# Experts' two-block groups: the bias of slabs 1 to 5 as a ScalarE write into PSUM instead of a product on TensorE

## The chip, the cores and the metric

One core of one Trainium2 chip runs the whole kernel. The metric is the device time of one execution in microseconds; three runs of the kernel before gave 2327.54, 2337.54 and 2335.89 us, median 2335.89.

## What is computed

One transformer layer for 1024 tokens of width 1024: modulation, norms, attention and a short convolution come first (about the first 700 us), then a mixture of 32 experts, of which each token uses four. Only the experts matter here:

```python
logits = jnp.einsum('td,de->te', hf, w_router) + b_router
top_logits, top_idx = lax.top_k(logits, TOP_K)          # TOP_K = 4, 32 experts

def expert_block(args):                                  # xe: the rows of one expert
    xe, e = args
    gu = xe @ w_gate_up[e] + b_gate_up[e]                # 1024 x 2048
    gate, up = jnp.split(gu, 2, axis=-1)
    gate = jnp.minimum(gate, SWIGLU_LIMIT)
    up = jnp.clip(up, -SWIGLU_LIMIT, SWIGLU_LIMIT)
    act = gate * jax.nn.sigmoid(SWIGLU_ALPHA * gate) * (up + 1)
    return act @ w_down[e] + b_down[e]                   # 1024 x 1024
```

## The kernel before, in words

`expert_block` (from line 1577) walks over groups of rows, expert after expert. A group is one block of 128 rows, or two blocks: 128 rows and up to 64 more. Which of the two a group is, is read at run time from a table; PE, ACT and DVE each hold both bodies and branch. SP (which issues the weight loads) has one body for both kinds.

A group computes six **slabs** of 512 output columns: slabs 0 to 3 are gate, up, gate, up, and slabs 4 and 5 the columns of the down projection. Each slab sums over 1024 rows of weights in two **halves**, so a group has 12 halves, numbered n = 0 to 11 (the list `HALVES`): slab j = 0 has halves 0 and 1, slab 1 halves 2 and 3, and so on; slabs 4 and 5 share halves 8 to 11 alternately. Slab j accumulates in PSUM bank 2·(j mod 3) for block 0 and the bank after it for block 1.

A half of weights is 1 MB. SP loads it into a ring of six raw buffers (`load`, line 1731; it waits in `vacated` until DVE has used up the buffer). ACT rounds it (`split` on ACT, line 1887, two instructions), DVE subtracts to get the low part (`split` on DVE, line 2013, two instructions), into four slots that come free as PE consumes them. ACT and DVE run three halves ahead of PE (`LEAD = 3`): at step n of its body an engine does the work of the group that is due, then `split(g, n + 3)`. So a group's halves 0 to 2 are split at the end of the group before.

PE (`half`, from line 2147) does for each 128 rows of weights three products for block 0 (high by high, high by low, low by high; line 2188) and two for block 1, whose 128 stationary columns hold 64 high and 64 low rows side by side. Block 1's two 64-row results are added up later by ACT and DVE (`gate_rows`, `up_rows`, `y_rows`, `both_halves`).

The **bias** is one more product per slab and block (line 2170), a 0/1 matrix `pick` that selects expert e from `bhl`, where all experts' biases lie in a high and a low part:

```python
mm = nc.tensor.matmul(to[0:ROWS[b], :], pick[:, 0:ROWS[b]], bhl[:, at:at + SL], start=False, stop=last)
```

`bhl` is made once at the start of the stage: the biases land in buffers 4 and 5 of the raw ring, are split by ACT and DVE (lines 1978, 1981 and 2105), and only when DVE has finished may SP load half 4 of the first group (`sp.wait_ge(bhl_ok, 2)` ahead of its loop).

A slab's first product overwrites its bank, after `vacated` (PE's, line 2145 on) has waited until the bank's last reader is done.

Of the kernel before, what the change touches and what calls it, by code (L numbers as in the profile page):

```python
# [6 lines left out]
ALU = mybir.AluOpType  # L7
# [1569 lines left out]
def expert_block(nc, s, a, out):  # L1577
# [17 lines left out]
    with ExitStack() as ctx:  # L1595
# [27 lines left out]
        two = sb("d_two", [1, 1], I32)  # L1623
        spare = sb("d_spare", [P, 1], F32)
        colf, coli = sb("d_colf", [P, E], F32), sb("d_coli", [P, E], I32)
        turned_x = psum[:, 6:8, :].rearrange("p a (k n) -> p (a k) n", n=P)
# [9 lines left out]
        xt_mm, xthi_ok, xt_ok = ([sem(f"d_{n}{b}") for b in range(2)] for n in ("xt_mm", "xthi_ok", "xt_ok"))  # L1636
        gu_mm, sg_ok, up_ok, act_ok = (sem("d_" + n) for n in ("gu_mm", "sg_ok", "up_ok", "act_ok"))
        gate_low, up_low, y_low = (sem("d_" + n) for n in ("gate_low", "up_low", "y_low"))
        gate_sum, up_sum, y_sum = (sem("d_" + n) for n in ("gate_sum", "up_sum", "y_sum"))
# [5 lines left out]
        def consumed(n, q):  # L1645
            return sum(counted(m, r) for m in range(n + 1) for r in range(2) if (m, r) <= (n, q))

        PER_GROUP = consumed(NH - 1, 1)
        RAW_CRED, UP_CRED, Y_CRED, DN_CRED = 2 * NRAW, 4, 2 * DN, 2 * DN
        ST_CRED = 16  # L1650
        W_CRED = PER_GROUP - consumed(NH - NW - 1, 1)

# [26 lines left out]
        def groups_ahead(eng, body):  # L1679
# [7 lines left out]
            eng.reg_mov(start, 0)  # L1687
            eng.reg_load(end, s.table[0:1, 0, 1:2])
            eng.reg_load(two_at, s.table[0:1, 1, 0:1])
            with eng.Fori(0, E) as e:  # L1690
                with eng.Fori(start, end) as g:
                    with eng.If(g + 1 > eng.snap(two_at)):
                        body(e, g, 2, read_next)
                    with eng.Else():
                        body(e, g, 1, read_next)
                eng.reg_mov(start, end)
                eng.reg_mov(end, next_end)
                eng.reg_mov(two_at, next_two)

        def slot_row(eng, e, gs, g, b):  # L1700
# [12 lines left out]
        with nc.Block() as block:  # L1713
            @block.sync
            def _(sp):
# [21 lines left out]
                def body(e, gs, g, blocks):  # L1737
                    with sp.If(g > 0):
                        for n in range(4):
                            load(e, g, n)  # L1740
                    for n in range(4, NH):
                        load(e, g, n)

                sp.sem_inc(wlo_ok, RAW_CRED)
# [5 lines left out]
                sp.wait_ge(bhl_ok, 2)  # L1750
                groups(sp, body, wants_two=False)
                g = total(sp)
# [126 lines left out]
            def _(act):  # L1879
# [46 lines left out]
                def turned(g, i, b, sh):  # L1926
# [4 lines left out]
                    else:  # L1931
                        nc.scalar.activation(at2[:, 4 * i:4 * i + 4, 0:HB],
                                             turned_x[:, KH:KT, 0:HB], ACT.Copy).then_inc(athi_ok, sh)

                def body(e, g, blocks, read_next):
                    sh = 2 // blocks
                    if blocks == 2:
                        xt_two(g + 1)
                    else:
                        act.sem_inc(xthi_ok[1], 2)  # L1940
                        for copied in (gate_low, up_low):
                            act.sem_inc(copied, 2)
                    for n in range(NH):
# [13 lines left out]
                        if n == 5:  # L1957
                            read_next(e)
                        if n == 10:
                            xt(g + 2)  # L1960
# [12 lines left out]
                nc.scalar.activation(sg[0][:, 0:1], s.eps[:, :], ACT.Gelu_apprx_sigmoid).then_inc(bhi_ok, 1)  # L1973
                act.sem_inc(y_ok, Y_CRED)
                split(0, 0)
                split(0, 1)
# [143 lines left out]
            def _(pe):  # L2120
# [34 lines left out]
                def half(g, n, b, sh, blocks):  # L2155

                    j, h = HALVES[n]
                    to = psum[:, 2 * (j % 3) + b, :]
                    if h == 0:
                        vacated(g, j, b, sh)  # L2160
# [4 lines left out]
                    def bias(last):  # L2165

                        at = (j % 2) * F + (j // 2) * SL if j < GU else 2 * F + (j - GU) * SL
                        if b == 0 and j < 2:
                            pe.wait_ge(bhl_ok, j + 1)
                        mm = nc.tensor.matmul(to[0:ROWS[b], :], pick[:, 0:ROWS[b]], bhl[:, at:at + SL], start=False, stop=last)  # L2170
                        if j == GU + DN - 1 and b == blocks - 1:
                            mm.then_inc(pick_free, 1)
                        return mm

                    closes = h == 1 and j == 0 and b == 0
                    if h == 1 and not closes:
                        bias(False)
# [6 lines left out]
                    for k in range(KH):  # L2184
                        if b == 0 and k % 2 == 0:
                            pe.wait_ge(wlo_ok, RAW_CRED + 2 * NH * g + 2 * n + k // 2 + 1)
                        for q, (m_, w_) in enumerate(products):
                            mm = nc.tensor.matmul(to, m_[:, KH * h + k, :], w_[n % NW][:, k, :],  # L2188
                                                  start=(h == 0 and k == 0 and q == 0),
                                                  stop=(h == 1 and k == KH - 1 and q == len(products) - 1 and not closes))  # L2190
                        if b == blocks - 1 and k % 2 == 1 and counted(n, k // 2):
# [7 lines left out]
                def body(e, gs, g, blocks):  # L2199
# [9 lines left out]
                    for n in range(2, NH):  # L2209
# [9 lines left out]
                        for b in range(blocks):  # L2219
                            half(g, n, b, sh, blocks)  # L2220

                xt(0, 1)
                groups(pe, body)
# [48 lines left out]
```

## Time and profile before

| | |
|---|---|
| three runs | 2327.54, 2335.89, 2337.54 us |
| median | 2335.89 us |
| span of the profiled execution | 2333.4 us |
| groups in the experts' stage | 36, of which 12 have two blocks |
| their order on PE's timeline | 1 of two blocks, 6 of one, 3 of two, 4 of one, 3 of two, 1 of one, 1 of two, 6 of one, 2 of two, 1 of one, 1 of two, 3 of one, 1 of two, 3 of one |
| distance of their starts on PE | one block 35.9 to 37.8 us; two blocks 60.0 to 60.8 us, the first 68.9 us |
| experts' stage on PE, first to last product | 716.1 to 2318.9 us |
| DMA, mean over the span | 250 GB/s |

The profile is of one execution. It gives that execution's span, from its first to its last instruction; no time of that same execution with what lies around the span is given, and the median of the runs is 2.5 us above the span. In the views, PE is TensorE's matmuls and PEld its weight loads, DVE is VectorE, ACT ScalarE, POOL GpSimd, SP SyncE; an engine's name with q is its instruction queue. A timeline or list of instructions gives the start, the duration, the engine, the line, the operation and out<-in by the program's names; a bracket tells how long the engine was idle before and what ended that. Matmul durations overlap, so the pace of PE is read from the distance of two starts.

### The profile page before, as it was taken

Reading aid. Unit: us, or ns where it says so; the run is one execution under the profiler, and the core shown is the slowest. Engines: PE = TensorE matmul, PEld = TensorE weight load, DVE = VectorE, ACT = ScalarE, POOL = GpSimd, SP = SyncE. Lnnn points to the kernel's source line nnn. Section 1 sums busy time; section 2 is a strip of 40 time slices with the busy share of each in tenths; the row PEclk is TensorE's granted clock in tenths of the full one; section 3 lists DMA queues with packets and bytes.
Section 4 is the critical chain, followed back from the end, with each engine's and each line's share of the span. In section 5 each row is a group of like instructions: output and inputs, shape, how many; then the busy total and the mean of one; then the engine's idle time right before and its main releaser. Section 6 shows DMA issues by size and latency. Waiting matters only on the chain.

```text
span 2333.4 us, 36927 instructions
## 1 busy us (share of the span) xinstructions
PE 2204.2 (94%) x10506; PEld 1822.6 (78%) x10507; DVE 1749.8 (75%) x2141; ACT 1297.3 (56%) x1739; POOL 867.0 (37%) x791
## 2 busy tenths in 40 slices
PE   5999997888967999999999999999999999999997
PEld 4778885776756788888888888888888888888886
DVE  5683422776766799977689877787999778799797
ACT  4332212674225577755567755566777556576575
POOL 2262004893235243532224322242344422244251
PEclk9999997999988999999999999999999999999998
DMA  7234205873337899977689967697999868799695
GB/s 259 90 114 149 59 8 141 249 204 116 109 100 261 276 367 372 379 284 238 224 299 375 366 221 236 228 331 258 382 378 375 300 218 296 256 346 382 227 372 168
DMA packets 295170, 583.98 MB, mean 250 GB/s; under 512 B 23936, under 2 KB 45456, under 8 KB 293008
## 3 DMA queue, kind: packets, MB, share of 16 engines
q1 hardware_dynamic: 267456, 510.07, 61.3%
q0 software_dynamic: 26608, 69.07, 10.7%
q10 hardware_dynamic: 1056, 4.19, 0.5%
q8 instruction: 28, 0.46, 0.1%
q14 instruction: 22, 0.18, 0.0%
HBM read 544.79 MB, written 44.24 MB: 252 GB/s over the span
## 4 chain that ended last, share of the span: by engine, by line
PE 68%; issue 1%; DMA 0%; DVE 0%; DVEq 0%; ACT 0%; POOL 0%; ACTq 0%; POOLq 0%
PE psum L2188 62%; PE psum L2170 3%; PE psum L2128 2%; PE psum L2138 2%; DMA d_xg<-xn_d,d_entry 0%; DMA d_entry<-list_d 0%; DVE d_wlo L2013 0%; DVEq L1713 0%; POOL d_spare L1801 0%; ACT d_whi L1887 0%; DVE d_bhl L2105 0%; DVE d_raw L2112 0%; DVE d_xtlo L1992 0%; DVE d_xt L1999 0%; ACT d_xthi L1894 0%
## 5 line engine op out<-in xcount | busy, mean ns | idle before, releaser
L2013 DVE TENSOR_TENSOR d_wlo<-d_raw,d_whi 128x1024 fp32r<-128x1024 f32 x578 | 675.4, 1219 | 118.6 <-ACT d_whi L1887 117.2
L1887 ACT ACTIVATE d_whi<-d_raw 128x1024 fp32r<-128x1024 f32 x578 | 578.8, 1054 | 110.1 <-PE psum L2188 96.3
L2188 PE MATMUL psum<-d_whi,d_xthi 128*128 128x512 f32 x1152 | 454.6, 395 | 5.0 <-issue 5.0
L2188 PE MATMUL psum<-d_whi,d_xtlo 128*128 128x512 f32 x1152 | 449.5, 390 | 0.0
L2188 PE MATMUL psum<-d_wlo,d_xthi 128*128 128x512 f32 x1152 | 449.5, 390 | 0.0
L1790 POOL DMA_INDIRECT out_dram<-d_yst,d_dest x49 | 158.7, 3239 | 719.7 <-DVE d_yst L2060 666.2
L2013 DVE TENSOR_TENSOR d_wlo<-slab,d_whi 128x1024 fp32r<-128x1024 f32 x292 | 343.6, 1218 | 14.0 <-ACT d_whi L1887 12.9
L1887 ACT ACTIVATE d_whi<-slab 128x1024 fp32r<-128x1024 f32 x292 | 292.4, 1054 | 6.7 <-PE psum L2188 6.4
L2188 PEld LDWEIGHTS psum<-d_whi,d_xthi 128*128 128x128 f32 x1152 | 217.1, 188 | 50.4 <-issue 6.9
L2188 PEld LDWEIGHTS psum<-d_whi,d_xtlo 128*128 128x128 f32 x1152 | 216.8, 188 | 45.9
L2188 PEld LDWEIGHTS psum<-d_wlo,d_xthi 128*128 128x128 f32 x1152 | 217.1, 188 | 43.4
L2188 PE MATMUL psum<-d_whi,d_athi 128*128 128x512 f32 x576 | 227.7, 395 | 0.0
L2188 PE MATMUL psum<-d_whi,d_atlo 128*128 128x512 f32 x576 | 224.6, 390 | 0.0
L2188 PE MATMUL psum<-d_wlo,d_athi 128*128 128x512 f32 x576 | 224.4, 390 | 0.0
L2188 PE MATMUL psum<-d_whi,d_xt 128*128 128x512 f32 x384 | 149.7, 390 | 0.2 <-DVE d_xt L1999 0.2
L2188 PE MATMUL psum<-d_wlo,d_xt 128*128 128x512 f32 x384 | 149.7, 390 | 0.0
L1929 ACT ACTIVATE d_athi<-psum 128x512 fp32r<-128x512 f32 x72 | 43.1, 599 | 189.3 <-PE psum L2138 189.3
L1781 POOL DMA_INDIRECT d_rowt<-topw_d,d_entry x72 | 126.7, 1760 | 22.6 <-issue 21.6
L2188 PEld LDWEIGHTS psum<-d_whi,d_atlo 128*128 128x128 f32 x576 | 108.1, 188 | 23.1
L2188 PEld LDWEIGHTS psum<-d_wlo,d_athi 128*128 128x128 f32 x576 | 108.3, 188 | 21.5
L2188 PEld LDWEIGHTS psum<-d_whi,d_athi 128*128 128x128 f32 x576 | 108.4, 188 | 20.1
L2170 PE MATMUL psum<-d_bhl,d_pick 128*128 128x512 f32 (+1 forms) x288 | 115.9, 402 | 2.4 <-DVE d_pick L2066 2.4
(347 smaller groups left out, 3976.2 us busy)
## 6 DMA issues: line engine op xcount, KB each, us to landing
slab<-in_w_gate_up_dram SPq DMA_DIRECT2D x144, 1024.0 KB, 7.5
d_raw<-in_w_gate_up_dram SPq DMA_DIRECT2D x144, 1024.0 KB, 8.1
d_raw<-in_w_down_dram SPq DMA_DIRECT2D x144, 1024.0 KB, 7.2
b_wp<-in_w_ada_dram POOLq DMA_DIRECT2D x16, 1024.0 KB, 8.3
slab<-in_w_in_dram SPq DMA_DIRECT2D x12, 1024.0 KB, 5.4
a_xin<-in_x_dram ACTq DMA_DIRECT2D x2, 2048.0 KB, 14.6
slab<-in_w_ada_dram SPq DMA_DIRECT2D x4, 1024.0 KB, 13.9
v_d<-a_vst POOLq DMA_DIRECT2D x16, 256.0 KB, 2.3
```

What stands on the lines that cost most here:

```text
L1781: pool.indirect_dma_start(out=rowt[b][:, :], out_offset=None, in_=s.topw_d[:, :], in_offset=bass.IndirectOffsetOnAxis(ap=entry[b][:, 2:3], ...
L1790: pool.indirect_dma_start(out=s.out, out_offset=bass.IndirectOffsetOnAxis(ap=dest[b][:, :], axis=0), in_=yst[b][:, :], in_offset=None, com ...
L1887: nc.scalar.activation(whi[n % NW][:, part, :], raw[n % NRAW][:, part, :], ACT.Copy).then_inc(whi_ok, 1)
L1929: nc.scalar.activation(athi[:, 4 * i:4 * i + 4, :].rearrange("p k n -> p (k n)"), psum[:, 6, :], ACT.Copy).then_inc(athi_ok, sh)
L2013: nc.vector.tensor_tensor(wlo[n % NW][:, part, :], raw[n % NRAW][:, part, :], whi[n % NW][:, part, :].bitcast(F32), ALU.subtract).then_inc ...
L2128: mm = nc.tensor.transpose(turned_x[:, k, :], xg[b][:, k * P:(k + 1) * P], s.ident[:, :])
L2138: mm = nc.tensor.transpose(psum[:, 6 + b, t * P:(t + 1) * P], act_t[b][:, t * P:(t + 1) * P], s.ident[:, :])
L2170: mm = nc.tensor.matmul(to[0:ROWS[b], :], pick[:, 0:ROWS[b]], bhl[:, at:at + SL], start=False, stop=last)
L2188: mm = nc.tensor.matmul(to, m_[:, KH * h + k, :], w_[n % NW][:, k, :], start=(h == 0 and k == 0 and q == 0), stop=(h == 1 and k == KH - 1 ...
```

## The change

In two-block groups, slabs 1 to 5 get no bias product. Instead SP loads the expert's bias row once per two-block group to all 128 partitions (`d_bias_rows`, 128x3072 fp32: one load of 1024 KB and one of 512 KB), ACT copies 512 columns of it into each block's bank before the slab's products begin (`bias_first`; for block 1 half of it, since that block's two halves are added up later; 1 is added for the up slabs, as `bhl` has it), and PE's first product of the slab accumulates onto that. Slab 0 keeps its two bias products, and one-block groups keep all six. PE waits for ACT's `preset` where it waited in `vacated`; ACT takes over that wait for slabs 1, 2 and 4. SP gets the two bodies that the other engines have. Six matmuls ahead of PE's loop write the six banks once.

```diff
+        bias_rows = sb("d_bias_rows", [P, 2 * F + D], F32)
+        BIAS_STEP = {0: 1, 1: 2, 3: 3, 5: 4, 7: 5}
+        PRE_CRED, PRE = 1, 2 * (GU + DN - 1)
...
                     for n in range(4, NH):
+                        if n == NRAW:
+                            bias(e, g, blocks)
                         load(e, g, n)
+
+                def bias(e, g, blocks):
+                    sp.wait_ge(preset, PRE_CRED + PRE * g)
+                    if blocks == 1:
+                        sp.sem_inc(bias_in, 32)
+                        return
+                    for cols, src in ((slice(0, 2 * F), a["b_gate_up"][0]), (slice(2 * F, 2 * F + D), a["b_down"][0])):
+                        sp.dma_start(bias_rows[:, cols], src[bass.ds(e, 1), :].broadcast_to([P, cols.stop - cols.start])
+                                     ).then_inc(bias_in, 16)
...
-                groups(sp, body, wants_two=False)
+                groups(sp, body)
...
+                def bias_first(g, j):
+
+                    if j == 1:
+                        act.wait_ge(bias_in, 32 * (g + 1))
+                    if j in (1, 2):
+                        act.wait_ge(y_ok, 2 * DN * g + 2 * j)
+                    if j == 4:
+                        act.wait_ge(up_ok, UP_CRED + pair_count(g, 0, 1, 1))
+                    one = 1.0 if j < GU and j % 2 else 0.0
+                    for b, share in enumerate((1.0, 0.5)):
+                        nc.scalar.activation(psum[:, 2 * (j % 3) + b, :], bias_rows[:, bias_at(j):bias_at(j) + SL],
+                                             ACT.Copy, bias=one * share, scale=share).then_inc(preset, 1)
...
+                        if blocks == 2 and n in BIAS_STEP:
+                            bias_first(g, BIAS_STEP[n])
...
-                    if h == 0:
+                    loaded = blocks == 2 and j > 0
+                    if h == 0 and loaded:
+                        pe.wait_ge(preset, PRE_CRED + PRE * g + 2 * (j - 1) + b + 1)
+                    elif h == 0:
                         vacated(g, j, b, sh)
...
-                    if h == 1 and not closes:
+                    if h == 1 and not closes and not loaded:
                         bias(False)
...
-                                                  start=(h == 0 and k == 0 and q == 0),
+                                                  start=(h == 0 and k == 0 and q == 0 and not loaded),
...
+                for bank in range(2 * 3):
+                    nc.tensor.matmul(psum[:, bank, :], s.ident[:, :], s.gate2[:, 0:SL], start=True, stop=True)
                 xt(0, 1)
                 groups(pe, body)
```

**ACT, the start of the two-block body.** `d_xt` is block 1's turned input, `d_whi` the rounded weights of half 3 (both its instructions) and then of half 4. Before:

```order
L1900 ACTIVATE d_xt<-psum 128x8x64
L1883 ISA
L1658 ISA
L1887 ACTIVATE d_whi<-d_raw 128x1024
L1662 ISA
L1887 ACTIVATE d_whi<-d_raw 128x1024
L1658 ISA
L1887 ACTIVATE d_whi<-d_raw 128x1024
```

Now:

```order
L1919 ACTIVATE d_xt<-psum 128x8x64
L1957 REGISTER_ALU
L1959 ISA
L1964 ACTIVATE psum<-d_bias_rows 128x512 x2
L1902 ISA
L1662 ISA
L1906 ACTIVATE d_whi<-d_raw 128x1024
L1666 ISA
L1906 ACTIVATE d_whi<-d_raw 128x1024
L1959 REGISTER_ALU
L1964 ACTIVATE psum<-d_bias_rows 128x512 x2
```

The first pair of bias writes, with its waits for the bias load and for the bank (L1957, L1959), now stands ahead of half 3's split, the second pair ahead of half 4's.

**SP, the loads of halves 5 and 6 in a group's body.** Before:

```order
L1731 DMA d_raw<-in_w_gate_up_dram 128x4x512
L1720 REGISTER_ALU
L1731 ISA
L1731 DMA slab<-in_w_gate_up_dram 128x4x512
```

Now, in the two-block body:

```order
L1739 DMA d_raw<-in_w_gate_up_dram 128x4x512
L1755 ISA
L1760 ISA
L1760 DMA d_bias_rows<-in_b_gate_up_dram 128x2048
L1760 ISA
L1760 DMA d_bias_rows<-in_b_down_dram 128x1024
L1728 REGISTER_ALU
L1739 ISA
L1739 DMA slab<-in_w_gate_up_dram 128x4x512
```

The two bias loads stand behind the load of half 5 and ahead of that of half 6.

**PE, block 0 at the border of halves 2 and 3 (slab 1) in the two-block body.** Before:

```order
L2188 MATMUL psum<-d_wlo,d_xt 128x512
L2170 MATMUL psum<-d_bhl,d_pick 128x512
L2186 REGISTER_ALU
L2188 MATMUL psum<-d_whi,d_xthi 128x512
L2188 MATMUL psum<-d_wlo,d_xthi 128x512
```

Now:

```order
L2227 MATMUL psum<-d_wlo,d_xt 128x512
L2225 REGISTER_ALU
L2227 MATMUL psum<-d_whi,d_xthi 128x512
L2227 MATMUL psum<-d_wlo,d_xthi 128x512
```

The bias product between the two halves is gone; block 1's, twelve products later, is gone in the same way.

## Rows read from the trace of the kernel before

**Rows 1.** Windows: us, then each engine's busy time, granted clock, DMA share, GB/s.

```profile
core 0: us, PE busy (x) PEld busy (x) DVE busy (x) ACT busy (x) POOL busy (x), PEclk, DMA share, GB/s
...
778.00:790.00 12.00, 6.97 (x23) 5.31 (x22) 7.14 (x9) 3.77 (x5) 4.45 (x5) 0.72 0.73 189
823.00:966.00 143.00, 143.00 (x662) 118.06 (x662) 135.49 (x141) 107.15 (x120) 63.63 (x60) 1.00 1.03 372
1003.00:1064.00 61.00, 61.00 (x288) 50.49 (x287) 43.37 (x50) 32.12 (x41) 18.19 (x15) 1.00 0.72 250
```

**Rows 2.** Groups of instructions, shapes apart: the bias products.

```profile
L2170 PE MATMUL psum<-d_bhl,d_pick 128*128 128x512 f32 x216 | 87.3, 404 | 2.4 <-DVE d_pick L2066 2.4
...
L2170 PE MATMUL psum<-d_bhl,d_pick 128*64 128x512 f32 x72 | 28.6, 397 | 0.0
```

**Rows 3.** The chain that ended last, start and us, in the first group.

```profile
734.12 0.23 PE psum L2170
...
779.98 5.03 issue
```

**Rows 4.** ACT's timeline in the two-block group from 1003 us.

```profile
1003.64 0.60 ACT L1900 ACTIVATE d_xt<-psum 128x512 fp32r<-128x512 f32 x1 [2.41 <-PE psum L2128]
1004.13 2.00 ACT L1887 ACTIVATE d_whi<-d_raw 128x1024 fp32r<-128x1024 f32 x2
1010.16 2.01 ACT L1887 ACTIVATE d_whi<-d_raw 128x1024 fp32r<-128x1024 f32 x2 [4.04 <-PE psum L2188]
...
1022.67 0.60 ACT L1912 ACTIVATE d_up_two<-psum 64x512 f32<-64x512 f32 x1 [3.77 <-PE psum L2188]
...
1053.05 1.09 ACT L1894 ACTIVATE d_xthi<-psum 128x512 fp32r<-128x512 f32 x2 [2.66 <-PE psum L2128]
```

**Rows 5.** PE's timeline there: the first products of halves 2 and 3.

```profile
1012.93 0.39 PE L2188 MATMUL psum<-d_whi,d_xthi 128*128 128x512 f32 x1
...
1017.69 0.39 PE L2188 MATMUL psum<-d_whi,d_xthi 128*128 128x512 f32 x1
```

**Rows 6.** SP's timeline: the loads of that group's halves 5 and 6.

```profile
994.85 0.37 SPq L1731 DMA_DIRECT2D d_raw<-in_w_gate_up_dram  x1
...
997.72 0.37 SPq L1731 DMA_DIRECT2D slab<-in_w_gate_up_dram  x1
```

**Rows 7.** DMA issues by tensor: KB each, median us to landing, 966 to 1012 us.

```profile
d_raw<-in_w_gate_up_dram SPq DMA_DIRECT2D x4, 1024.0 KB, 9.4
```

**Rows 8.** ACT's timeline in the first group.

```profile
720.47 2.00 ACT L1887 ACTIVATE d_whi<-d_raw 128x1024 fp32r<-128x1024 f32 x2
732.82 2.01 ACT L1887 ACTIVATE d_whi<-d_raw 128x1024 fp32r<-128x1024 f32 x2 [10.36 <-DMA d_raw<-in_w_gate_up_dram]
...
744.19 2.01 ACT L1887 ACTIVATE d_whi<-d_raw 128x1024 fp32r<-128x1024 f32 x2 [0.49 <-DMA d_raw<-in_w_down_dram]
```

**Rows 9.** SP's timeline in the first group: the loads of halves 4 and 5.

```profile
727.60 1.06 SPq L1731 DMA_DIRECT2D d_raw<-in_w_gate_up_dram  x2
```

**Rows 10.** PE's timeline: half 2 of the first group; the start of the second group.

```profile
729.42 0.39 PE L2188 MATMUL psum<-d_whi,d_xthi 128*128 128x512 f32 x1
...
785.01 0.79 PE L2188 MATMUL psum<-d_whi,d_xthi 128*128 128x512 f32 x1 [5.03 <-issue]
...
788.99 0.40 PE L2188 MATMUL psum<-d_whi,d_xthi 128*128 128x512 f32 x1
```

**Rows 11.** DMA issues as in group 7: whole span, then 724 to 760 us.

```profile
slab<-in_w_in_dram SPq DMA_DIRECT2D x12, 1024.0 KB, 5.4
...
d_raw<-in_w_down_dram SPq DMA_DIRECT2D x4, 1024.0 KB, 13.3
```

**Rows 12.** Timelines: fp32 matmuls at 545 us; PE's and ACT's start in the stage.

```profile
545.71 5.37 PE L1460 MATMUL psum<-modacc,ones_all 128*128 128x512 f32 x8 [0.99 <-PEq L769]
...
701.38 1.28 ACT L1973 ACT_TABLE_LOAD   x1 [11.14 <-PEq L1084]
...
711.06 1.97 PE L2128 MATMUL psum<-ident,d_xg 128*128 128x128 f32 x8 [20.74 <-DMA d_xg<-xn_d,d_entry]
```

**Rows 13.** What SP's queue waited for, whole span: us in total, times, longest.

```profile
SPq L1731 <- DVE d_wlo L2013: 1204.9, 391, 8.5
```

More of the change, by code:

```diff
@@ L1637, in expert_block @@
         gu_mm, sg_ok, up_ok, act_ok = (sem("d_" + n) for n in ("gu_mm", "sg_ok", "up_ok", "act_ok"))
+        bias_in, preset = sem("d_bias_in"), sem("d_preset")
         gate_low, up_low, y_low = (sem("d_" + n) for n in ("gate_low", "up_low", "y_low"))
@@ L1687, in groups_ahead @@
             eng.reg_mov(start, 0)
-            eng.reg_load(end, s.table[0:1, 0, 1:2])
+            eng.reg_load(next_end, s.table[0:1, 0, 1:2])
+            eng.reg_alu(end, next_end, 1, ALU.max)
             eng.reg_load(two_at, s.table[0:1, 1, 0:1])
@@ L1696, in groups_ahead, with bias_at @@
                 eng.reg_mov(start, end)
-                eng.reg_mov(end, next_end)
+                eng.reg_alu(end, next_end, 1, ALU.max)
                 eng.reg_mov(two_at, next_two)
+        def bias_at(j):
+            return (j % 2) * F + (j // 2) * SL if j < GU else 2 * F + (j - GU) * SL
         def slot_row(eng, e, gs, g, b):
@@ L1939, in body @@
                     else:
+                        act.sem_inc(preset, PRE)
                         act.sem_inc(xthi_ok[1], 2)
@@ L1974, in _ @@
                 act.sem_inc(y_ok, Y_CRED)
+                act.sem_inc(preset, PRE_CRED)
                 split(0, 0)
@@ L2165, in bias @@
                     def bias(last):
-                        at = (j % 2) * F + (j // 2) * SL if j < GU else 2 * F + (j - GU) * SL
+                        at = bias_at(j)
                         if b == 0 and j < 2:
@@ L2170, in bias @@
                         mm = nc.tensor.matmul(to[0:ROWS[b], :], pick[:, 0:ROWS[b]], bhl[:, at:at + SL], start=False, stop=last)
-                        if j == GU + DN - 1 and b == blocks - 1:
+                        if j == (GU + DN - 1 if blocks == 1 else 0) and b == blocks - 1:
                             mm.then_inc(pick_free, 1)
@@ L2188, in half @@
                             mm = nc.tensor.matmul(to, m_[:, KH * h + k, :], w_[n % NW][:, k, :],
-                                                  start=(h == 0 and k == 0 and q == 0),
-                                                  stop=(h == 1 and k == KH - 1 and q == len(products) - 1 and not closes))
+                                                  start=(h == 0 and k == 0 and q == 0 and not loaded),
+                                                  stop=(h == 1 and k == KH - 1 and q == len(products) - 1 and not closes),
+                                                  skip_group_check=loaded)
                         if b == blocks - 1 and k % 2 == 1 and counted(n, k // 2):
```

## The prediction

> **What bounds the kernel now.** I read three views. The windows come first [rows 1]: in a window of one-block groups and in a two-block group, PE is busy all the time at the full granted clock of 1.00 (2.4 GHz); DVE is at 135.5 of 143 us in the first, but at 43.4 of 61 us in the second. Busy matmuls overlap, so PE's timeline decides next [rows 5]: half 2 of a two-block group begins at 1012.93 us, half 3's first weight product at 1017.69. Between lie 20 products and one bias product: 4.76 us, or 0.227 us for each of 21, with no hole. Third the chain of waits [rows 3], which runs through PE's products and gives 0.23 us to a bias product. So in a two-block group, what PE need not do shortens the stage, provided nothing else becomes late.
>
> The exceptions are at the stage's start. PE's largest idle time inside it, 5.03 us put down to issue, stands at the first one-block group [rows 3, 10]; and ACT waited 10.36 us for half 4 of the first group [rows 8] while PE still had halves split earlier.
>
> **The removed products.** 288 bias products ran. The 72 of the 64-row shape are six for each two-block group: 12 such groups [rows 2]. Of 12 products each now keeps two, so 12 × 10 = 120 go, at 0.23 us [rows 3]: **-27.6 us**, all on PE's path, if PE never waits for a preset.
>
> The Trainium skill ("TensorE: Matmul & The Clock Gate", section "Back-to-back issue gap") gives a sustained 131 ns per 512-column matmul in a stream of weight loads and matmuls; by it the 120 would be worth an estimated 15.7 us. Here the measured pace is 227 ns [rows 5], and I sum with that.
>
> **The added ACT writes.** Ten per two-block group, 128x512. No row has ACT write PSUM. The nearest is the pair that reads PSUM in the same shape, 1.09 us for two [rows 4]; five pairs are 5.5 us a group. Free of charge is the lower end, 1.09 us per pair on PE's path the upper (12 × 5.5 = 65 us). I take no loss on the path after the first group, because ACT has idle time after the places of insertion: 4.04 us ahead of half 4's split, 3.77 us ahead of the up rows [rows 4]. These are waits for PE and swallow a pair each. Without that cover a pair would move a split by 1.09 us, and half 3 still has room: split by ACT from 1004.13 [rows 4], needed at 1017.69 [rows 5].
>
> **The bias load, where a one-block group ran before.** SP issues it between the loads of halves 5 and 6, at 994.85 and 997.72 [rows 6], say 995.7. Loads there land after 9.4 us [rows 7]; the bias is 1.5 such loads behind half 5. At 2.84 us per load (worked out below) it lands near 995.7 + 9.4 + 2.8 = 1008. ACT comes to its wait at 1004.24, after `d_xt` [rows 4], so it waits some 4 us, and half 3's split, queued behind it, moves from 1004.13 to about 1009. With 2 us on ACT and as much on DVE it is ready by 1013.5, before 1017.69 [rows 5]. The first preset is there by 1009, ahead of half 2 at 1012.93. Nothing lost, 4 us to spare. Behind another two-block group the queue is emptier (DMA share 0.72 against 1.03 [rows 1]), so less. SP's two further issues (0.37 us each by rows 6) and its second body are hidden by the 1204.9 us that its queue waited for DVE [rows 13]; its new wait for `preset` asks for the previous group's step 7, while load 6 waits for step 9 there.
>
> **The bias load of the first group.** Here nothing covers it. Halves 4 and 5 can only be loaded from 727.60 on, done issuing at 728.66 [rows 9], and the bias loads stand behind. Half 4 landed at 732.8 and half 8, four loads later, at 744.2 [rows 8]: 11.4 / 4 = 2.84 us per load. Half 5 and 1.5 loads of bias: 732.8 + 2.5 × 2.84 = 739.9. ACT, in order, stands at the first pair until then, and half 3's split, once at 720.47 [rows 8], is queued behind. PE wants to begin half 2 at 729.42 [rows 10]; it gets the first preset at 739.9 + 0.6 (half a pair, rounded up) = 740.5: **+11.1 us**. Bounds: a 1024 KB load on a quiet queue takes 5.4 us, in this very stretch 13.3 [rows 11]; from an issue at 729.0 and 0.6 later that is PE at 735.0 or at 742.9, a loss of 5.6 or 13.5 us. I take 11.1, since this queue's own pace gives it. What is late next: half 3's split, at 741.0 + 2 us and a first DVE part of 1.2, is ready at about 743, before PE has done half 2. The later pairs cost ACT about 1 us each, while PE needs 4.5 us per half, so no second stall.
>
> **The clock after that stall.** After the 5.03 us without work, nine product steps took 785.01 to 788.99 = 3.98 us instead of 9 × 0.227 = 2.04 [rows 10], and the granted clock of that window is 0.72 [rows 1]: 1.2 GHz for part of it, 2.4 for the rest. An 11 us hole should do the same: **+1.9 us** (bounds: 0, and 3.9 if it lasts twice as long).
>
> **The six matmuls ahead.** Four fp32 matmuls of this shape (line 1460, two rows each) took 5.37 us [rows 12], so six take 8.1 us. PE starts after 701.4 and waits until 711.06 for gathered rows [rows 12]; it is done near 709.8. Cost nothing (bounds: a gain of 1 us if the clock is up earlier; a loss of 1 if all run at half rate).
>
> **Sum.** -27.6 + 11.1 + 1.9 = -14.6 us against a span of 2333.4, so 2318.8; on the median of the runs, 2.5 us above the span, **2321.3 us**, 0.63% faster. With the bounds of the landing alone the saving is 12.2 to 20.1 us.
>
> **The rivals.**
> - *The bias lands late at every change from one to two blocks* (the slower side). By the order of the groups there are six such places. For it: DMA share 1.03 [rows 1] and the 13.3 us of rows 11. Against: 9.4 us [rows 7] and 4 us to spare. It decides from 2.4 us of PE stall at each (14.6 / 6). With a landing 8 us later than worked out, each costs 4 + 1.9 us: 2321.3 + 35 = 2357 us. Chance 0.05.
> - *The first stall costs more:* ACT's and SP's new code is fetched for the first time on the path, as PE's 5.03 us of issue [rows 3] may be, or ACT and DVE catch up slower than worked out. About 5 us: 2326. Chance 0.20.
> - *The gain stays only where a two-block group follows another* (5 of 12), because DVE at 135.5 of 143 us [rows 1] sets the pace of one-block groups. 5 × 2.3 - 13.0 = -1.5: 2337 with the losses. Against: PE is busy without a hole there too. Chance 0.07.
> - *A removed product gives back less than its step,* since its neighbours move apart; at 131 ns the saving is 15.7 - 13.0 = 2.7: 2333. The even steps of rows 5 speak against it. Chance 0.03. (The skill's sentence above would have it so.)
> - *No first stall:* 2335.9 - 27.6 = 2308. The bias would have to land by 729, when it is issued. Chance 0.03.
>
> **How the numbers follow.** The forecast has 0.62. A measurement of this kernel can tell about 0.5% from no change, here 11.7 us: its border is 2324.2. Faster: forecast and no stall, 0.65. Same: the longer first stall, the DVE bound and the smaller price, 0.30. Slower: 0.05. The range takes the bounds of the landing (2315.8 to 2323.7), the longer stall at 2326, and about 3 us on the low side and 5 on the high for runs that themselves lie 10 us apart: 2313 to 2331. It leaves out 0.18.
>
> **What would show it.** Right: every two-block group but the first 2.3 us shorter on PE, with 242 products instead of 252; in the first group one PE wait of about 11 us for ACT's first bias write, behind ACT's wait for `d_bias_rows`; then nine slow products; one-block groups unchanged at about 36 us. Wrong: PE waits for `psum` writes of ACT in groups after a one-block group; or a first stall far from 11 us; or one-block groups that grow by what two-block ones lose.

## The result and the profile after

The changed kernel takes **2316.61 us** (median of four runs, 2313.82 to 2321.53); the kernel before, run beside it, 2334.68 us. The ratio is 0.9932 with a 95% interval of 0.9917 to 0.9947, so it is faster by 0.68%, or 15.9 us (the two medians lie 18.1 us apart). The forecast was 2321.3 us and 0.63%. The profiled execution took 2321.53 us with a span of 2319.9 us; times are 1.6 us above their spans in all four runs.

Windows of the changed kernel: the stretch behind the first stall, the window of one-block groups and a two-block group [rows 1]; columns as there.

```profile
core 0: us, PE busy (x) PEld busy (x) DVE busy (x) ACT busy (x) POOL busy (x), PEclk, DMA share, GB/s
738.00:744.00 6.00, 4.69 (x12) 3.71 (x13) 2.72 (x3) 5.42 (x8) 1.55 (x5) 0.56 1.04 394
834.00:977.00 143.00, 143.00 (x663) 118.16 (x662) 135.43 (x141) 106.96 (x121) 62.24 (x60) 1.00 1.03 372
1015.00:1073.00 58.00, 58.00 (x274) 48.27 (x273) 42.80 (x50) 37.28 (x51) 15.08 (x15) 1.00 0.86 311
```

PE is busy throughout in both kinds of group, as before. In the two-block group ACT has 37.28 us of work in 58, where it had 32.12 in 61, which is the ten writes. DMA moves 311 GB/s for 58 us instead of 250 for 61, or 18.0 MB instead of 15.3: the bias row's 1.5 MB, and another 1.2 MB of loads that fall into this window.

Groups of instructions with shapes apart [rows 2]: the bias products that are left.

```profile
L2209 PE MATMUL psum<-d_bhl,d_pick 128*128 128x512 f32 x156 | 62.9, 403 | 1.9 <-DVE d_pick L2102 1.9
...
L2209 PE MATMUL psum<-d_bhl,d_pick 128*64 128x512 f32 x12 | 4.8, 397 | 0.0
```

168 of 288 are left; 120 went. ACT's writes in their place, in the same view:

```profile
L1964 ACT ACTIVATE psum<-d_bias_rows 128x512 f32<-128x512 f32 x120 | 66.2, 583 | 40.6 <-DMA d_bias_rows<-in_b_down_dram 39.3 <-DVE d_up L2062 1.3
```

A write takes 583 ns, near the 545 ns of the nearest row (1.09 us for two [rows 4]); a pair takes 1.10 to 1.12 us. ACT's idle time ahead of them, 39.3 us, is seven waits for the bias row. Who pays for them is told by PE's waits inside the stage (engine line waited for: total, times, longest):

```profile
engine line waited for: us in total, times, longest us
PE psum L2227 <- ACT psum L1964: 11.5, 1, 11.5
PE psum L2227 <- DVE d_wlo L2049: 5.8, 1, 5.8
```

PE waited for ACT's writes once, 11.5 us (the second row is the idle time of PE at the border from the first group to the second, called the hole below; e7 to e9 tell of it). It is the first group, on SP's timeline [rows 9], ACT's [rows 8] and PE's [rows 10], in this order (SP, ACT, PE):

```profile
709.97 17.05 SPq L1739 DMA_DIRECT2D d_raw<-in_w_gate_up_dram  x4
727.29 0.35 SPq L1760 DMA_DIRECT2D d_bias_rows<-in_b_gate_up_dram  x1
727.83 0.60 SPq L1760 DMA_DIRECT2D d_bias_rows<-in_b_down_dram  x1
```

```profile
718.22 0.57 ACT L1919 ACTIVATE d_xt<-psum 128x512 fp32r<-128x512 f32 x1
738.58 1.12 ACT L1964 ACTIVATE psum<-d_bias_rows 128x512 f32<-128x512 f32 x2 [19.79 <-DMA d_bias_rows<-in_b_down_dram]
739.63 1.99 ACT L1906 ACTIVATE d_whi<-d_raw 128x1024 fp32r<-128x1024 f32 x2
```

```profile
727.39 0.39 PE L2227 MATMUL psum<-d_wlo,d_xt 128*128 128x512 f32 x1
739.31 0.79 PE L2227 MATMUL psum<-d_whi,d_xthi 128*128 128x512 f32 x1 [11.52 <-ACT psum L1964]
739.90 0.63 PE L2227 MATMUL psum<-d_wlo,d_xthi 128*128 128x512 f32 x1
...
743.31 0.39 PE L2227 MATMUL psum<-d_whi,d_xthi 128*128 128x512 f32 x1
```

From the last product ahead of the stall to the next is 11.91 us; then nine steps take 739.31 to 743.31 = 4.00 us instead of 9 × 0.227 = 2.04 [rows 5], and the granted clock of that window is 0.56, so PE ran at 1.2 GHz for part of it and at 2.4 for the rest.

At the six places where a two-block group follows a one-block group the other six waits lie, 2.5 to 4.3 us each, and they cost nothing. ACT's timeline at the first of them, with the group's beginning as in rows 4, and PE's half 2 and half 3 there [rows 5]:

```profile
1014.90 0.60 ACT L1919 ACTIVATE d_xt<-psum 128x512 fp32r<-128x512 f32 x1 [2.41 <-PE psum L2164]
1017.99 1.12 ACT L1964 ACTIVATE psum<-d_bias_rows 128x512 f32<-128x512 f32 x2 [2.49 <-DMA d_bias_rows<-in_b_down_dram]
1019.05 1.99 ACT L1906 ACTIVATE d_whi<-d_raw 128x1024 fp32r<-128x1024 f32 x2
```

```profile
1024.19 0.39 PE L2227 MATMUL psum<-d_whi,d_xthi 128*128 128x512 f32 x1
...
1028.73 0.39 PE L2227 MATMUL psum<-d_whi,d_xthi 128*128 128x512 f32 x1
```

The first write is done near 1018.6, 5.6 us ahead of PE's half 2 (at the six places 3.8 to 5.6; behind another two-block group 8.0). Half 2 to half 3 now takes 4.54 us for 20 products; it was 4.76 for 21.

**Where the 13.5 us of span went.** Worked out from the starts of the groups on PE's timeline: the eleven later two-block groups are shorter by 26.0 us together (58.0 us on average instead of 60.4: 2.36 us each for ten products); the first one is longer by 11.6 us (80.5 instead of 68.9); the 24 one-block groups are longer by 2.0 us; the stage begins 1.3 us earlier; what follows it is 0.2 us longer.

### The profile page after: what moved, and what is told of

The parts are those of the page before. It is cut to its first block, busy times and chain, and to the rows that moved or that the text cites. A ratio compares the mean times of both kernels' runs of the same rounds, so it can differ in the third digit from the quotient of the medians.

```text
span 2319.9 us, 37146 instructions
## 1 busy us (share of the span) xinstructions
PE 2186.5 (94%) x10398; PEld 1807.4 (78%) x10399; DVE 1751.8 (76%) x2141; ACT 1358.8 (59%) x1859; POOL 846.2 (36%) x791
## 4 chain that ended last, share of the span: by engine, by line
PE 65%; DMA 2%; issue 1%; DVE 0%; POOL 0%; POOLq 0%; DVEq 0%; SPq 0%; ACT 0%; ACTq 0%
PE psum L2227 60%; PE psum L2164 2%; PE psum L2174 2%; PE psum L2209 2%; DMA d_xg<-xn_d,d_entry 1%; DMA d_entry<-list_d 1%; DMA d_bias_rows<-in_b_down_dram 0%; POOL d_spare L1820 0%; DVE d_bhl L2141 0%; POOL d_roww L1879 0%; DVE d_wlo L2049 0%; DVE d_yst L2096 0%; DVEq L1721 0%; DVE d_xtlo L2028 0%; POOLq L1672 0%
## 5 line engine op out<-in xcount | busy, mean ns | idle before, releaser
L2227 PE MATMUL psum<-d_whi,d_xthi 128*128 128x512 f32 x1152 | 456.0, 396 | 17.4 <-ACT psum L1964 11.5
L1809 POOL DMA_INDIRECT out_dram<-d_yst,d_dest x49 | 145.8, 2975 | 714.7 <-DVE d_yst L2096 666.7
L2227 PEld LDWEIGHTS psum<-d_whi,d_xthi 128*128 128x128 f32 x1152 | 217.8, 189 | 63.5 <-issue 13.5
L1948 ACT ACTIVATE d_athi<-psum 128x512 fp32r<-128x512 f32 x72 | 43.1, 598 | 182.3 <-PE psum L2174 182.3
L1800 POOL DMA_INDIRECT d_rowt<-topw_d,d_entry x72 | 119.9, 1665 | 22.6 <-issue 21.6
L1793 POOL DMA_INDIRECT d_xg<-xn_d,d_entry x48 | 67.1, 1397 | 102.2 <-DMA d_entry<-list_d 96.4
```

Source lines behind the costliest of these rows:

```text
L1793: pool.indirect_dma_start(out=xg[b][0:ROWS[b], :], out_offset=None, in_=s.xn_d[:, :], in_offset=bass.IndirectOffsetOnAxis(ap=entry[b][:, 0 ...
L1800: pool.indirect_dma_start(out=rowt[b][:, :], out_offset=None, in_=s.topw_d[:, :], in_offset=bass.IndirectOffsetOnAxis(ap=entry[b][:, 2:3], ...
L1809: pool.indirect_dma_start(out=s.out, out_offset=bass.IndirectOffsetOnAxis(ap=dest[b][:, :], axis=0), in_=yst[b][:, :], in_offset=None, com ...
L1948: nc.scalar.activation(athi[:, 4 * i:4 * i + 4, :].rearrange("p k n -> p (k n)"), psum[:, 6, :], ACT.Copy).then_inc(athi_ok, sh)
```

## The experiments

All times below are medians (line numbers shift by a few from kernel to kernel), with ratios to the kernel before as it ran beside them. The groups' distances are worked out for each profile from PE's timeline; "later" means all but the first two. So a group's distance includes what PE loses at the border behind it.

| kernel | us | ratio, 95% | first group | second (one block) | later two-block, mean | later one-block, mean |
|---|---|---|---|---|---|---|
| before | 2334.7 | 1 | 68.9 | 37.8 | 60.4 | 36.2 |
| after | 2316.6 | 0.9932 [0.9917, 0.9947] | 80.5 | 38.9 | 58.0 | 36.2 |
| e1 first load early | 2305.6 | 0.9881 [0.9864, 0.9898] | 67.7 | 38.5 | 58.0 | 36.2 |
| e2 products gone | 2297.0 | 0.9841 [0.9825, 0.9858] | 63.2 | 36.0 | 58.0 | 36.2 |
| e3 writes alone | 2349.0 | 1.0050 [1.0025, 1.0075] | 83.2 | 38.6 | 60.4 | 36.2 |
| e4 ahead of half 4 | 2314.0 | 0.9919 [0.9894, 0.9944] | 76.3 | 37.4 | 58.0 | 36.1 |
| e5 all groups | 2344.2 | 1.0038 [1.0025, 1.0052] | 66.9 | 37.8 | 58.0 | 37.8 |
| e6 ahead of half 9 | 2357.0 | one run | 68.7 | 38.3 | 62.6 | 36.2 |
| e7 early load, shorter code | 2300.3 | 0.9851 [0.9831, 0.9871] | 63.1 | 36.0 | 58.0 | 36.1 |
| e8 as e2, longer code | 2305.9 | 0.9881 [0.9861, 0.9901] | 67.5 | 38.6 | 58.0 | 36.2 |
| e9 before, shorter code | 2326.8 | 0.9974 [0.9964, 0.9985] | 65.6 | 36.0 | 60.4 | 36.2 |
| e10 all groups, earlier | 2323.1 | 0.9945 [0.9923, 0.9967] | 61.7 | 35.3 | 58.0 | 37.2 |

### e1: the first bias load ahead of everything

```diff
 def bias(e, g, blocks):
-    sp.wait_ge(preset, PRE_CRED + PRE * g)
-    ...
+    with sp.If(g > 0):
+        sp.wait_ge(preset, PRE_CRED + PRE * g)
+        ...
...
+bias_load(slice(0, 1))
 sp.wait_ge(xg_in[0], 16)
 load(0, 0, 2)
 load(0, 0, 3)
```

> The changed kernel, but SP issues the first group's bias load at the start of the stage, before its loads of halves 2 to 5; all later bias loads stay where they are. Theory (the loss of the first group is only that its bias load stands behind halves 4 and 5): PE's wait of 11.9 us ahead of half 2 and the nine half-rate steps behind it go, the first group takes 68.9 - 2.4 = 66.5 us instead of 80.5, and the kernel about 2316.6 - 13.9 = 2303 us. Rival 1 (the hole only passes on to the next late thing, half 4's weights or their split): the first group stays above 72 us and the kernel above 2308. Rival 2 (1.5 MB ahead of the loads of halves 2 to 5 delays those by 1.5 x 2.84 = 4.3 us, and PE with them): the first group takes about 71 us, the kernel about 2307.

Measured: 2305.62 us, 11.0 below the changed kernel; first group 67.7 us. ACT's timeline and PE's at half 2:

```profile
716.97 0.58 ACT L1924 ACTIVATE d_xt<-psum 128x512 fp32r<-128x512 f32 x1
717.44 1.10 ACT L1969 ACTIVATE psum<-d_bias_rows 128x512 f32<-128x512 f32 x2
718.48 1.99 ACT L1911 ACTIVATE d_whi<-d_raw 128x1024 fp32r<-128x1024 f32 x2
```

```profile
726.17 0.39 PE L2232 MATMUL psum<-d_wlo,d_xt 128*128 128x512 f32 x1
726.40 0.39 PE L2232 MATMUL psum<-d_whi,d_xthi 128*128 128x512 f32 x1
...
774.40 0.39 PE L2232 MATMUL psum<-d_wlo,d_at 128*128 128x512 f32 x1
780.84 0.79 PE L2232 MATMUL psum<-d_whi,d_xthi 128*128 128x512 f32 x1 [6.05 <-DVE d_wlo L2054]
```

ACT no longer waits, PE goes from one half to the next in 0.23 us, and the slow steps there are gone: the first group's loss was the place of one load, and it hid nothing behind it. Both rivals fall, though the time alone does not separate 2305.6 from rival 2's 2307: the first group is 67.7 us and not 71, and in e7, which has this load too but not the hole, it is 63.1 us, where e2, which has neither, takes 63.2. What stays is a hole of 6.44 us at the border to the second group, a relative of the 5.03 us "issue" of before [rows 3, 10].

### e2: the products taken away, nothing put in their place

```diff
...
-if h == 1 and not closes:
+if h == 1 and not closes and (blocks == 1 or j == 0):
     bias(False)
```

Two small edits stand beside it, and the changed kernel has both: the last product that is left signals that `pick` is free, and ACT and DVE, once per expert, take the end of the next expert's groups through a maximum with 1 instead of a move. e8 has both too, e9 the second.

> The kernel before with nothing but the ten bias products left out of each two-block group: no bias load, no ACT writes, no new waits, so the output lacks the bias of slabs 1 to 5 there. Theory (a removed product gives back a whole step, and the added writes and loads after the first group cost nothing): every two-block group, the first among them, 2.3 to 2.4 us shorter, in all 27.6 to 28.3 us, about 2334.7 - 28 = 2307 us. Rival 1 (a product is worth 131 ns): 15.7 us less, 2319. Rival 2 (writes and loads do cost something that the changed kernel hides in the sum): two-block groups here are clearly shorter than the 58.45 us of the changed kernel, say 57.5, and the kernel is at 2297.

Measured: 2297.04 us, 10 below the theory's number and on that of rival 2. Yet rival 2's sign is absent: the later two-block groups take exactly the 58.0 us of the changed kernel, so loads and writes cost them nothing, and a product is worth 2.36 / 10 = 0.236 us. The surplus lies elsewhere: the hole behind the first group is missing here (0.56 us from product to product instead of 5.42) and the second group takes 36.0 us. Neither theory had that, so the agreement with rival 2's 2297 is chance; e7 to e9 are about it.

### e3: loads, writes and waits without the gain

```diff
-if h == 1 and not closes and not loaded:
+if h == 1 and not closes:
...
-start=(h == 0 and k == 0 and q == 0 and not loaded),
+start=(h == 0 and k == 0 and q == 0),
```

> The changed kernel with all its bias loads, ACT writes and waits, but with the bias products kept too and each slab's first product overwriting the bank, so the writes are waited for and then thrown away. Theory (only the first group pays for loads and writes): eleven two-block groups at 60.8 us as before, the first at 68.9 + 13.9 = 82.8 us; the kernel at 2334.7 + 14 = 2349 us, with 13 to 15 for the first two groups together. Rival (ACT's 1.1 us per pair or the loads are on the path): five pairs cost up to 5.5 us per two-block group, any part of which shows there as groups longer than 60.8 us; all of it would be 65 us, 2400.

Measured: 2348.98 us, as the theory had it. First group 83.2 us, the later two-block groups 60.4 as before. What the change adds is paid once, in the first group.

### e4: the bias load two loads earlier

```diff
-if n == NRAW:
+if n == 4:
     bias(e, g, blocks)
```

> The changed kernel with the bias load ahead of half 4's load instead of half 6's, in every two-block group. Theory (the first bias lands in the order of the queue, 2.84 us for each 1 MB load ahead of it): two loads fewer ahead, so it lands 5.7 us sooner, PE's first wait falls from 11.9 to about 6 us, the nine slow steps stay, and the kernel is at about 2316.6 - 5.7 = 2311 us; the later groups unchanged at 58.45 us. Rival (the landing is set by the sum of all traffic in that stretch, or by the first fetch of code on ACT or SP, not by the place in the queue): PE's first wait stays above 10 us, and the kernel within 2 us of 2316.6.

The first write on ACT and the half that waits for it on PE:

```profile
734.18 1.12 ACT L1964 ACTIVATE psum<-d_bias_rows 128x512 f32<-128x512 f32 x2 [14.46 <-DMA d_bias_rows<-in_b_down_dram]
```

```profile
734.91 0.79 PE L2227 MATMUL psum<-d_whi,d_xthi 128*128 128x512 f32 x1 [6.17 <-ACT psum L1964]
```

PE's wait fell from 11.5 to 6.2 us, 5.3 for two loads, or 2.7 each: near the queue's pace of 2.84 us per load that the prediction took. The slow steps behind it were twelve and not nine. In the profiles the first group is 4.2 us shorter; the medians differ by 2.6 us, with runs of either kernel spread over 8 to 10 us, so the time alone would not have settled this.

### e6: the later loads three loads later

```diff
-if n == NRAW:
+if n == 9:
     bias(e, g, blocks)
```

(on e1, whose first load stays early)

> The kernel with the first bias load at the start, and the later bias loads ahead of half 9's load instead of half 6's: three loads of 1 MB later, some 8 to 10 us. Theory (the first preset of a two-block group behind a one-block group comes 3.8 to 5.6 us ahead of PE, no more): PE waits 3 to 6 us for ACT's first bias write at each of the six places where a two-block group follows a one-block group, with some 2 us of half-rate steps behind each; none where it follows a two-block group (8.0 us ahead); the kernel at about 2305.6 + 6 x 5 = 2336 us. Rival (a bias load issued later lands sooner after its issue, since SP's queue waits for DVE and not for DMA): the waits stay under 1 us, the kernel within 4 us of 2305.6.

Measured: 2357.01 us (one run). PE's waits in the stage and PE's timeline at the first of the six places:

```profile
PE psum L2232 <- ACT psum L1969: 34.4, 10, 6.1
```

```profile
1010.70 0.39 PE L2232 MATMUL psum<-d_wlo,d_xt 128*128 128x512 f32 x1
1016.22 0.79 PE L2232 MATMUL psum<-d_whi,d_xthi 128*128 128x512 f32 x1 [5.14 <-ACT psum L1969]
```

The six two-block groups behind one-block groups grew by 6.8 to 9.0 us, 46.7 us together, the five others by 1.0 at most. That is more than the expected 6 x 5 us and 2336: with the waits of 4.4 to 6.1 us came 1.5 to 3.0 us of slow steps, and four of the two-block groups behind another one waited a little too, where none was expected. So the 4 us to spare were real, and three loads use them up: the mechanism of the prediction's slower rival exists.

### e7, e8, e9: the hole behind the first group

```diff
 for k in range(KH):
-    if b == 0 and k % 2 == 0:
-        pe.wait_ge(wlo_ok, RAW_CRED + 2 * NH * g + 2 * n + k // 2 + 1)
+    if b == 0 and n == 0 and k % 2 == 0:
+        pe.wait_ge(wlo_ok, RAW_CRED + 2 * NH * g + k // 2 + 1)
+    if b == 0 and n > 0 and k == 0:
+        pe.wait_ge(wlo_ok, RAW_CRED + 2 * NH * g + 2 * n + 2)
```

This is e7 on e1, and e9 on the kernel before (with the small edit on ACT and DVE named at e2). e8 is e2 with this ahead of PE's loop:

```diff
+for n in range(20):
+    pe.sem_inc(unused, 1)
 xt(0, 1)
 groups(pe, body)
```

> The kernel with the first bias load at the start, and PE's code shortened: PE waits once per half for the low weights (for both their parts) instead of once per part, for halves 1 to 11 of both bodies, which takes 22 instructions out of its loop. Nothing computed changes. Theory (the hole of 5.4 to 6.4 us behind the first group, which only the kernel without bias products lacked, is PE's sequencer waiting for a piece of its own code: that kernel fetched 27 pieces of 16 KB on PE's instruction queue, the others 28, and its code was 20 instructions shorter): 27 pieces here too, the hole shrinks from 6.4 us to under 1, the second group falls from 38.5 to 36.0 us, and the kernel to 2305.6 - 8.5 = 2297 us. Rival 1 (the hole hangs on what the first group does, its ACT writes and bias loads, which that kernel lacked too): 28 or 27 pieces, but the hole stays and the time is within 2 us of 2305.6. Rival 2 (the later first wait of a half costs PE something): every group grows, by up to 1.2 us where the second part of a half comes just in time.

> The kernel without bias products and without loads and writes, with 20 increments of an unused semaphore on PE ahead of its loop (about 1 us while PE waits for gathered rows). As in that kernel the output lacks the bias of slabs 1 to 5 in two-block groups. Theory (the length of PE's code decides): 28 pieces on PE's instruction queue instead of 27, a hole of 5 to 6 us behind the first group, the second group 37.8 to 38.9 us instead of 36.0; the kernel at about 2297 + 7.5 = 2304.5 us. Rival (the hole hangs on bias products or writes, not on the code's length): no hole, 2297 us.

> The kernel before, with PE's code shortened by the same 22 instructions (one wait per half for the low weights) and nothing else. Theory (the hole behind the first group belongs to the length of PE's code and has nothing to do with the bias): 27 pieces on PE's instruction queue, the hole of 5.4 us gone, the second group 36.0 us instead of 37.8; 7 us less than before, about 2327 us, and the bias change with its first load at the start is then worth 2327 - 2300 = 27 us against it. Rival (the hole has a second cause in the kernel before, such as the last bias product or the freeing of the pick matrix): the time stays at 2334.

Measured: 2300.29, 2305.87 and 2326.78 us. The queues of the profile's page, first of the changed kernel, then of e7 (packets, MB, share of 16 engines):

```profile
q8 instruction: 28, 0.46, 0.1%
```

```profile
q8 instruction: 27, 0.44, 0.1%
```

e2, e7, e9 and e10 have 27 packets and no hole (0.5 to 0.6 us at the border); all others have 28, and a hole of 5.4 to 6.5 us. e8, which differs from e2 by 20 increments of a semaphore on PE, has 28 and a hole of 6.40 us, and e7, which differs from e1 in PE's waits alone, has 27 and none. One packet is 0.46 MB / 28 = 16 KB.

The trace shows where PE's sequencer stands. The branch at the end of the two-block body, over the one-block body (the first of the two instances on each line), in the kernel before, in the changed kernel and in e7 (shortest, median and longest duration in ns, starts in us):

```profile
L1674 PEldq COMPARE_BRANCH  x2: 217/2747/5277, 775.7 to 784.3; - x2
```

```profile
L1678 PEldq COMPARE_BRANCH  x2: 217/3135/6053, 785.3 to 794.6; - x2
```

```profile
L1678 PEldq COMPARE_BRANCH  x2: 217/276/336, 773.8 to 777.4; - x2
```

It takes 5.28 us before, 6.05 us after and 0.34 us in e7. In the changed kernel it lasts from 785.28 to 791.33, and one packet of the instruction queue comes in the meantime, the only one between 780.6 and 793 us; in the window 788.8 to 789.9:

```profile
q8 instruction: 1, 0.02, 5.3%
```

In all eight kernels with a hole this branch takes 5.2 to 6.3 us and ends 1.4 to 1.6 us after such a packet has landed; in the four without one it takes 0.3 us. What the sequencer does next is seen in its loads of the table's registers (line 1671), in the changed kernel and in e7:

```profile
L1671 PEldq TENSOR_LOAD <-table x1: 308/308/308, 792.1 to 792.1; - x1
```

```profile
L1671 PEldq TENSOR_LOAD <-table x1: 306/306/306, 774.9 to 774.9; - x1
```

In the changed kernel that is 3.0 us after PE's last product of the group (789.11), in e7 2.7 us before it (777.64). With the code at hand the sequencer runs ahead and the loads hide behind products; without it the products run out first, and then the loads (lines 1671 to 1673, three of some 0.8 us each with what goes with them) are on the path too. So the hole is PE's wait for a piece of its own code on the first pass through the loop's end; the profile's "DVE d_wlo" and "issue" are what it names when nothing better is seen.

The Trainium skill ("Runtime: NRT & Kernel Launch", section "Instruction fetch mechanics") has engines fetch code in 16 KiB blocks, in sequence, and stall at a taken branch whose target isn't held. The packets of 16 KB and the branch of 6.05 us agree with it.

### e5 and e10: one-block groups too

```diff
-if blocks == 2 and n in BIAS_STEP:
-    bias_first(g, BIAS_STEP[n])
+if n in BIAS_STEP:
+    bias_first(g, BIAS_STEP[n], blocks, sh)
...
-loaded = blocks == 2 and j > 0
+loaded = j > 0
```

e5 is this on e1, with a bias load in every group; e10 also has the later loads ahead of half 4 and e7's shorter code.

> The kernel with the first bias load at the start, and the same replacement in the 24 one-block groups: five more products gone there, five ACT writes and one bias load of 1.5 MB added. Theory 1 (PE sets the pace of one-block groups too): 5 x 0.23 = 1.1 us off each, 34.8 us instead of 35.9, 24 x 1.1 = 27 us, to about 2279 us. Theory 2 (DMA sets the pace as soon as a group has to move more: the five one-block groups in a row moved 372 GB/s at a DMA share of 1.03, 13.4 MB in 35.9 us; 14.9 MB at that rate take 40.1 us, at the highest rate of a short stretch, 430 GB/s, 34.7): 36 to 40 us a group, up to 100 us lost, about 2350. Theory 3 (DVE, 135.5 of 143 us busy there): 34.8 us is just possible, 34.0 would be its floor. In all three the hole behind the first group goes as well, since PE's code becomes shorter; that part is about 8 us.

> The kernel with the replacement in all 36 groups, with every later bias load two loads earlier (ahead of half 4's instead of half 6's), and PE's code shortened by one wait per half as before. Theory 1 (one-block groups lost because ACT, in order, stood up to 7 us at the bias load with the splits queued behind it, and DVE has no slack to catch up): two loads earlier, some 5.4 to 5.7 us, takes most of these waits away, one-block groups fall from 37.8 us on average to 35 to 36, and the kernel to 2344 - 24 x 2 - 8 = 2288 us, below the best so far. Theory 2 (the DMA engines are full: 395 GB/s at a share of 1.05; 14.9 MB a group cannot pass in less than 37.7 us): one-block groups stay at 37.5 us or more wherever several follow each other, and the kernel at 2344 - 8 = 2336 us or above.

Measured: 2344.22 and 2323.08 us. A window of one-block groups in e5 and one in e10 (each somewhat less than four of them), then ACT's waits in e5 and in e10:

```profile
823.00:966.00 143.00, 135.41 (x600) 110.43 (x599) 128.82 (x132) 110.06 (x134) 49.25 (x60) 0.96 1.05 395
```

```profile
815.00:960.00 145.00, 136.91 (x618) 112.11 (x617) 131.26 (x135) 110.77 (x135) 52.80 (x60) 0.98 1.05 399
```

```profile
ACT psum L1968 <- DMA d_bias_rows<-in_b_down_dram: 111.6, 23, 7.0
```

```profile
ACT psum L1968 <- DMA d_bias_rows<-in_b_down_dram: 43.1, 18, 4.3
...
ACT d_whi L1908 <- DMA d_raw<-in_w_down_dram: 26.4, 24, 3.6
```

In e5 ACT stood 111.6 us at the bias row and PE has holes (135.41 of 143 us busy). Two loads earlier, 43.1 us are left, but now ACT also waits for weights, 24 times. In e10 the first two of several one-block groups take 35.1 to 35.3 us, near theory 1; of those that follow, single ones reach 39 to 43, and the six in a row behind the first group average 37.2 us, near theory 2's 37.7. The kernel's time lies between theory 1's 2288 us and theory 2's 2336. So both were half right: the order of the queue costs part, as the step from e5 to e10 shows. That the rest is the DMA engines' floor (14.9 MB a group at the 399 GB/s and 1.05 of e10's window take 37.3 us) is argued from these figures; no run moved fewer bytes in the same order. DVE, at 131.26 of 145 us there, is less busy than in the changed kernel's window. Products that PE saves there are not worth 1.5 MB. e5's hole behind the first group stayed, against what was expected of it: 28 packets, 5.65 us, its code was not short enough.

## Why the prediction was right, point by point

**The products, -27.6.** Measured -28.3 (12 × 2.36; the first group's by e2 against e9, 65.6 - 63.2 = 2.4): 0.236 us each instead of 0.23. The rival price of 131 ns is out: the Trainium skill ("TensorE: Matmul & The Clock Gate", section "Back-to-back issue gap") gives it for a sustained stream, and no run here shows it; half 2 to half 3 still takes 0.227 us a product.

**The first group's bias load, +11.1.** Measured +11.7 (11.91 - 0.23). The landing was foretold at 739.9 and came at 738.5; PE's half 2 would have been at 727.6 instead of 729.4, since the stage began 1.3 us earlier and PE's wait for `d_pick` was 0.5 us shorter (1.9 instead of 2.4 [rows 2]). PE came 1.8 us earlier and the first write 1.2, and this is why the loss is 0.6 us larger. e1 removes it, e4 halves it by the queue's pace.

**The nine slow steps, +1.9.** Measured +2.0. That they are nine again, as behind the shorter hole of before, is luck: behind the 17 idle times of 4.4 us or more that PE has inside the stage in the twelve profiles, 7 to 14 steps are slow and cost 1.4 to 3.0 us more than at 0.227 each, and a longer idle time does not have more of them. e3 has the same stall, 12.0 us, and 14 slow steps behind it.

**ACT's writes and the later loads, 0.** Shown by e2 (58.0 us without them) and e3 (60.4 us with them and the products). The margin at the six places, 3.8 to 5.6 us against 4 worked out, is shown by e6, where three loads use it up. That SP's wait and second body are hidden shows in the same groups.

**The six matmuls, 0.** They took 7.85 us where 8.1 were worked out, and PE waited for gathered rows all the same:

```profile
700.79 7.85 PE L2263 MATMUL psum<-gate,ident 128*128 128x512 f32 x12 [12.06 <-PEq L1084]
710.00 1.10 PE L2164 MATMUL psum<-ident,d_xg 128*128 128x128 f32 x8 [1.36 <-DMA d_xg<-xn_d,d_entry]
```

**What the sum left out.** The hole behind the first group grew from 5.42 to 6.22 us (from product to product) and its slow steps from nine to fourteen, +0.8 and +1.0 us. I had named PE's 5.03 us only as a possible pattern for ACT's and SP's new code, in the rival of a longer first stall; it was PE's own code, it stood in both kernels, and a few instructions decide it. Two one-block groups were 0.6 and 0.8 us longer, and in each PE waited for gathered rows (0.4 and 0.6 us); only some profiles show that, and its cause stays open. Against these stand a stage that began 1.3 us earlier and the shorter wait for `d_pick`. All terms together, with 1.0 for the later one-block groups and 0.2 behind the stage: -28.3 + 11.7 + 2.0 + 0.8 + 1.0 + 1.0 - 1.3 - 0.5 + 0.2 = -13.4, and the spans differ by 13.5. So the sum's -14.6 came near because its terms were right within 0.7 us each, and also because what it left out, 3.0 us one way and 1.8 the other, partly cancels.

**From span to time.** The profiled run is 0.2 us from the forecast by chance: it is the slowest of four, and the median is 4.7 us lower. The step that added 2.5 us for the median was a weak one, since time minus span is 1.6 us here (1.6 to 1.9 in the experiments' runs but two), and the rest was scatter.

The best version found is e7, 2300.29 us, 1.5% below before. Against e9, which has no hole either, the replacement with its first load early is worth 2326.8 - 2300.3 = 26.5 us: nearly all of the 28.3 that the products were worth.

## What to carry to other kernels

When work moves from a bound engine to an idle one through a load, price the load once for each kind of place: steady state, every border, and the first time round, where its queue still holds what everyone waits for. A load that depends on nothing should be issued ahead of what must wait. A free write needs an engine with slack and also a queue with bandwidth: the same exchange that pays in two-block groups (0.86 of DMA share) loses in one-block groups (1.03).

## What the runs showed that was not expected

- **Code length.** Twenty instructions more or less on PE decide whether a fetch of 16 KB falls on the loop's first pass: 5 to 7 us with the slow steps behind it, by the first two groups (before against e9 5.1, e2 against e8 6.9, e1 against e7 7.1); the medians differ by 6.0, 8.8 and 5.3 us. A kernel that drops instructions can gain or lose that by accident, so an experiment that leaves work out should have its instruction queue's packets compared before its time is read.
- **The stage's start.** In the profiles of twelve kernels whose code ahead of the stage is practically the same, the first product comes between 709.2 and 716.9 us. That is about as much as the runs of one kernel are spread, and a difference of a few us is safer read from the stage's own groups than from the whole span.
